# A PEER layer on one core: VectorE's eight heads of selecting without a loop, and a half product after each gate step

**Profile.** The page is one execution under the profiler, slowest core; times in us unless marked ns, Lnnn a source line. Parts: engine busy times, 40 slices in busy tenths (PEclk is TensorE's granted clock), DMA queues, the critical chain, the costliest instruction groups (busy, mean ns, idle before and its releaser), DMA issues. The chain is left out here.

```text
span 4091.9 us, 62946 instructions
## 1 busy us (share of the span) xinstructions
PE 3733.3 (91%) x21687; PEld 3298.7 (81%) x21687; DVE 3030.5 (74%) x5237; ACT 1466.2 (36%) x2548; POOL 1670.7 (41%) x1277
## 2 busy tenths in 40 slices
PE   6999999998899999799888889888886999999997
PEld 5776777775677877698888888888886999999996
DVE  5677777777753413469999999784463999999998
ACT  3455555566543433322222222233342222222222
POOL 2433434443212112025555555632222656566562
PEclk9999999998999999899999999989997999999998
DMA  2111111111343313158888888845448999999995
GB/s 86 44 52 47 52 41 48 47 50 65 123 181 113 113 36 115 53 190 309 307 290 317 316 316 308 320 173 219 167 152 329 387 390 389 387 391 387 388 391 201
DMA packets 316060, 848.09 MB, mean 207 GB/s; under 512 B 28752, under 2 KB 124240, under 8 KB 311888
## 3 DMA queue, kind: packets, MB, share of 16 engines
q1 hardware_dynamic: 202384, 400.92, 28.7%
q0 software_dynamic: 110592, 402.70, 25.9%
q10 hardware_dynamic: 2880, 41.94, 2.5%
HBM read 726.96 MB, written 118.49 MB: 207 GB/s over the span
## 5 line engine op out<-in xcount | busy, mean ns | idle before, releaser
L1922 POOL DMA_INDIRECT join_urow<-in_u_rows,select_row_now x384 | 510.8, 1330 | 510.7 <-issue 244.9
L2652 POOL DMA_INDIRECT spread_vrow<-in_v_rows,spread_row_of x384 | 543.3, 1415 | 379.3 <-DVE spread_y L2723 263.6
L163 PE MATMUL spread_banks<-spread_ahi,spread_vhi 128*128 128x384 f32 (+1 forms) x2048 | 638.0, 312 | 35.7 <-DVE spread_acc L2713 20.9
L163 PE MATMUL select_products<-h_hi,shared_pair_hi 128*128 128x256 f32 (+2 forms) x1728 | 575.6, 333 | 98.5 <-DVE shared_raw_low L1736 89.0
L164 PE MATMUL spread_banks<-spread_alo,spread_vhi 128*128 128x384 f32 (+1 forms) x2048 | 635.1, 310 | 0.0
L165 PE MATMUL spread_banks<-spread_ahi,spread_vlo 128*128 128x384 f32 (+1 forms) x2048 | 634.9, 310 | 0.0
L163 PE MATMUL shared_carry<-shared_wide_hi,shared_w_hi 128*128 128x512 f32 x1408 | 559.4, 397 | 28.6 <-DVE shared_wide_lo L591 11.2
L164 PE MATMUL select_products<-h_lo,shared_pair_hi 128*128 128x256 f32 (+2 forms) x1728 | 569.8, 330 | 2.8 <-issue 2.8
L165 PE MATMUL select_products<-h_hi,shared_raw_low 128*128 128x256 f32 (+2 forms) x1728 | 569.5, 330 | 2.2 <-issue 2.1
L164 PE MATMUL shared_carry<-shared_wide_lo,shared_w_hi 128*128 128x512 f32 x1408 | 554.8, 394 | 0.0
L165 PE MATMUL shared_carry<-shared_wide_hi,shared_w_lo 128*128 128x512 f32 x1408 | 554.4, 394 | 0.0
(11 more groups left out here) (304 smaller groups left out, 6911.9 us busy)
## 6 DMA issues: line engine op xcount, KB each, us to landing
spread_vraw<-in_peer_v SPq DMA_DIRECT2D x128, 512.0 KB
shared_raw<-in_select_pairs SPq DMA_DIRECT2D x104, 512.0 KB
gates<-spread_stage ACTq DMA_DIRECT2D x20, 2048.0 KB, 15.0
spread_act<-gelu_u SPq DMA_DIRECT2D x128, 320.0 KB
spread_graw<-gates SPq DMA_DIRECT2D x128, 320.0 KB
gelu_u<-front SPq DMA_DIRECT2D x92, 320.0 KB, 4.1
shared_w_raw<-in_w_mix SPq DMA_DIRECT2D x56, 512.0 KB, 3.6
join_uraw<-in_peer_u SPq DMA_DIRECT2D x36, 512.0 KB
```

Source lines behind the costliest of these rows:

```text
L163: nc.tensor.matmul(out, whi, xhi, start=(first and i == 0), stop=False)
L1922: nc.gpsimd.indirect_dma_start(picks.slots[s][:], None, u_rows, bass.IndirectOffsetOnAxis(row_now[:, t, j:j + 1], 0)).then_inc(row_loaded[ ...
L2652: nc.gpsimd.indirect_dma_start(v_slots[s][:], None, v_rows, bass.IndirectOffsetOnAxis(row_of[:, par, t, j:j + 1], 0)).then_inc(row_loaded[ ...
```

**Timings so far.**

| what | value |
| --- | --- |
| median of 3 runs | 4106.17 us (4091.32 to 4109.74) |
| the profiled execution | 4093.63 us, span 4091.9 us |
| TensorE busy | 3733.3 us (91%) |
| VectorE busy | 3030.5 us (74%) |
| ScalarE busy | 1466.2 us (36%) |
| GpSimd busy | 1670.7 us (41%) |
| heads of selecting and tail | from about 1690 to 2680 us |
| gate steps and last tiles of u | from about 2680 to 3110 us |
| values | from about 3110 us to the end |

**Task.**

```python
q = (h @ w_pq).reshape(b, s, PEER_HEADS, 2, PEER_HALF)          # 8 heads
sc = jnp.einsum('bshpc,pnc->bshpn', q, sub_keys)                # 2 x 128 keys
top_v, top_i = lax.top_k(sc, PEER_TOPK)                         # 16 of each
cand = (top_v[..., 0, :, None] + top_v[..., 1, None, :]).reshape(...)
best_v, best_i = lax.top_k(cand, PEER_TOPK)                     # 16 of the sums
expert = i1 * PEER_KEYS + i2                                    # a row number below 16384
gate = jax.nn.softmax(best_v, axis=-1)
a = jnp.einsum('bthkd,btd->bthk', u_emb[expert], h_blk)
act = jax.nn.gelu(a) * gate
out = jnp.einsum('bthk,bthkd->btd', act, v_emb[expert])
```

**Change tried.** VectorE's loop over the heads is written out, so that its eight heads are straight code; the other engines keep their loops. The row numbers of a head are made for all three tiles by one operation and then copied into the kept lists, and GpSimd waits for the first of these four instead of all six. In the tail the gates of the last head come ahead of its dots, and the dots are spread over the third to the tenth tile. In the spread phase, for four of the five token tiles, a half product follows every gate step (eight of them), where three came after pairs of steps; the fifth tile stays as it was.

```diff
@@ gpsimd, fetch
                 if k == 0:
-                    pool.wait_ge(rows_made, hd * (2 * GT) + 2 * GT)
+                    pool.wait_ge(rows_made, hd * (GT + 1) + 1)
@@ vector, rows
             def rows(hd):
                 dve.wait_ge(hit_summed, hd + 2)
+                one, two = [res[:, c, ND:NT, ds(hd, 1), :].rearrange("p t a k -> p t (a k)") for c in range(2)]
+                nc.vector.scalar_tensor_tensor(out=row_now[:], in0=one, scalar=float(KEYS), in1=two, op0=ALU.mult, op1=ALU.add
+                                               ).then_inc(rows_made, 1)
+                dve.wait_ge(rows_made, hd * (GT + 1) + 1)
                 for t in range(GT):
-                    one, two = [res[:, c, ND + t, ds(hd, 1), :].rearrange("p a k -> p (a k)") for c in range(2)]
-                    for dst in (row_now[:, t], picks.rows[t][:, ds(hd * K, K)]):
-                        nc.vector.scalar_tensor_tensor(out=dst, in0=one, scalar=float(KEYS), in1=two, op0=ALU.mult, op1=ALU.add
-                                                       ).then_inc(rows_made, 1)
+                    nc.vector.tensor_copy(picks.rows[t][:, ds(hd * K, K)], row_now[:, t]).then_inc(rows_made, 1)
@@ vector, after body
-            heads(dve, body)
+            for hd in range(PH):
+                body(hd, hd == 0, hd == PH - 1)
@@ vector, tail
             for j in range(2 * TAIL_PAIRS):
                 tail_low(j)
-                dots(PH - 1, 4 * j, 4 * j + 4)
                 if j == 1:
                     gates(PH - 1)
+                if j >= 2:
+                    dots(PH - 1, PICKS * (j - 2) // 8, PICKS * (j - 1) // 8)
             turned_low(4)
             turned_low(5)
-            dots(PH - 1, 8 * TAIL_PAIRS, PICKS)
             keep(PH - 1)
@@ spread phase
-        FIRST, BETWEEN = 5, 3
+        FIRST, BETWEEN = 5, (8, 8, 8, 8, 3)
-        REST = 2 * PER[ND - 1] - FIRST - BETWEEN
+        REST = 2 * PER[ND - 1] - FIRST - BETWEEN[ND - 1]
@@ halves and order
-            return every[:FIRST], every[FIRST:FIRST + BETWEEN], every[FIRST + BETWEEN:]
+            return every[:FIRST], every[FIRST:FIRST + BETWEEN[tt]], every[FIRST + BETWEEN[tt]:]
-            for st in range(0, STEPS, 2):
+            for st in range(STEPS):
                 step(tt * STEPS + st)
-                step(tt * STEPS + st + 1)
-                for n, h in between[st // 2:st // 2 + 1]:
+                at = st if BETWEEN[tt] == STEPS else st // 2 if st % 2 else STEPS
+                for n, h in between[at:at + 1]:
                     half(n, h)
```

**Estimate beforehand.** VectorE was taken to bound the selecting heads, the order of work the gate stage. Gains of 20 us (loop), 3 (row numbers, early gates), 27 (gate waits) and some 10 (clock) sum to 60 us: 4046 us, range 4015 to 4085.

**After the run.** New time over old: 0.9906, so faster.

The changed kernel takes 4062.57 us in the median of four runs (4057.99 to 4066.01), against 4101.4 us for the kernel before beside it. The ratio is 0.9906, with a 95% interval of 0.9878 to 0.9934: faster by 38.8 us. The forecast said 4046 us.

A forecast was written before the change was run, and what follows sets the result against it.

The forecast's parts named there:

- 27 of the 33.7 us: Gate stage: TensorE's waits for VectorE's second gate product, 25.1 + 8.6 us, shrink in four of five tiles by 27 us.
- some 10 us more by the clock: Gate stage: TensorE's clock no longer falls in its waits for the gates, a gain of some 10 us.
- 17.0 us of waiting for late tiles of u: Gate stage: the 17.0 us behind the split of late tiles stay, since the gates' store still crowds the loads.
- the loop: 20 us were counted for it: Selecting heads: straight-line code removes most idle time at and behind the back edge, some 4 us in six heads; 20 us counted.
- The 6.8 us of short stalls behind the back edge: Selecting: VectorE's 6.8 us of unexplained waits at the cuts, read as the loop fetching its code again.
- the gates ahead of the last dots: Tail: these gates fill time in which VectorE waits for rows; together with one operation for all row numbers, 3 us gained.
- The strongest way to a slower kernel: Selecting: unrolled code fetched while DMA engines are full stalls three times a head in six heads, costing 94 us; slower 0.05.

**Why the prediction was right in its direction and range, and too high in its size.**

**The main cause is the order of gate steps and half products.** In the gate stage, from the copy of the last dots to the first weighing of values, the forecast was that four of five token tiles would lose 27 of the 33.7 us in which TensorE waited for VectorE's gates, and some 10 us more by the clock, 37 in all. The stage shrank by 36.1 us, from 423.5 to 387.4. The kernel before with this order and nothing else took 4054.69 us against 4089.28, a ratio of 0.9914; the whole change has 0.9906. What TensorE waited for gates fell from 33.7 to 6.7 us, by 27.0. TensorE's busy time fell by another 15.8 us. By the granted clocks of the stage, 0.91 and 0.93, the time at half clock fell from 2 x 0.09 x 423.5 = 76 to 2 x 0.07 x 387.4 = 54 us, which is worth an estimated 11 us; that the clock is in it is shown by the last gate steps of a tile, 3.60 us at 0.50 before and 1.96 us at 1.00 after. What the rest of the 15.8 us is stays open.

**The waits behind the store of the gates stayed, but changed their place.** The forecast left 17.0 us of waiting for late tiles of u as they were. They became 8.1 us, and the wait for a gelu, whose output buffer is held by a transfer of some 19 us beside the store, rose from 8.9 to 24.9 us. The store begins when a tile's gates are done, and only six half products lie between it and the next gate steps now, where there were eleven. So TensorE's idle time fell by 20.3 us and not by the 27.0 of the gates alone, and its busy time by 15.8 and not by 10: that 37 and 36.1 agree so closely is in part luck.

**The term that came out too large is the loop: 20 us were counted for it, and about 11 came.** The heads run from the first row numbers of head 0 to the last ones of head 7. With the loop they took 797.0, 782.0, 781.0 and 783.2 us in four traces, written out 773.8, 772.3, 769.9 and 768.3: the medians are 782.6 and 771.1, 11 us apart. The long waits at the loop's back edge, its jump to the next head, did go, 15.0 us in five, and the forecast read them rightly as the loop fetching its code: in all four traces with the loop each of the five waits holds one instruction packet (a transfer of 8 KB of program code), and a program with VectorE's loop moves 99 packets on that queue over the whole program where one with written-out code moves 87 or 88. Two things were mis-sized. The 6.8 us of short stalls behind the back edge were read as the same; but only two of the 24 short stalls there have an instruction packet beside them, and the three other traces with the loop have none of these stalls, so they belonged to that execution. And a part of what is left turns into waiting for fetched rows, from 1795 to 2560 us 10.2 to 15.5 us in the four traces without the loop, 4.4 to 7.9 us in the four with it. The Trainium skill, in Runtime: NRT & Kernel Launch, section Instruction fetch mechanics, says that a taken branch to code outside the window that the sequencer holds makes it fetch that code before it goes on. The traces agree: 2.9 to 3.2 us of idle time with no other cause and one instruction packet at each of the back edges, in all four traces with the loop, and no such wait in those without. Counted by these waits alone, the gain would have been 15 us.

**In the stages, the early gates cost what the loop won.** The forecast gave the gates ahead of the last dots, with the row numbers, 3 us of gain, since VectorE waits for rows there anyway. But gates wait for ScalarE's exponent, which its program order puts behind weight splits that wait for loads. VectorE stood 21.3 us with rows fetched and unread, and the tail, from the last row numbers to the copy of the last dots, grew from 96.8 to 107.3 us. The changed kernel with dots and gates in the old order had a tail of 95.8 us, and that wait was 4.3. The forecast had read where VectorE waited and not what the moved operation waits for.

**So the sum by stages is 36 + 11 - 11 = 36 us, and 39 were measured, with an interval of 27 to 50.** 60 had been forecast: 37 for the gates, 20 for the loop, 3 for the tail. Neither the 11 us of the heads nor the 11 of the tail shows in a total by itself: the kernel before with the loop written out and nothing else had a ratio of 0.9991 (0.9975 to 1.0008), a gain of 10 us at most, and the change with its tail put back to the old order 0.9924 (0.9900 to 0.9949). They are read from the stages, and that they reach the total in full is not shown.

**The strongest way to a slower kernel did not come about.** Straight code was to stall while it is fetched with the DMA engines full, three times a head. With it VectorE shows 0.3 us of idle time without a cause in the whole select phase, at a DMA share of 0.87 over the heads. The 5.2 us stall in the dots, from which the price came, stands in the first trace of the kernel before alone, and no instruction packet falls into it: it priced something else than a fetch of code. The sum was off as well: 94 us on the forecast's 4046 are 4140 and not 4150.

**The difference of the two first traces misleads.** They differ by 28.1 us, 4091.9 and 4063.8: heads 23 less, tail 10 more, gates 36 less, values (first to last addition) 20 more. Of the 23 some 15, and all of the 20, are chance as far as a second trace of the kernel before tells: it had heads 15 us shorter and values 25 us longer than the first; against it the change is -8 in the heads and -5 in the values.

**What to carry to other kernels.**

Where an engine waits in bursts for a producer that is idle at other times, spread the producer's steps over the work that waits for nothing: here one half product behind each step took out most of the waits and kept the clock up as well. Before an operation is moved ahead, look at what it waits for and where that stands in its own engine's order; 0.3 us of exponent, behind three weight splits that waited for loads, held VectorE up for 21 us. And size a short stall from more than one execution: what two traces of the same code don't share isn't there to be won.

**What the runs showed of the hardware that was not expected.**

The value stage is the same code in all eight traces and took 872 to 897 us. Most of its iterations take 28.0 us; in the first trace of before every second or third one takes about 29, while in the other traces slower ones of 29 to 35 us also come in groups of two to four, one to three such groups a trace, and once one takes 40.2 us. Where the stage took 893 us (the changed kernel) and not 872 (the first trace of before), VectorE waits longer for fetched rows (12.1 us against none) and for the high parts of the values (16.2 against 5.1), TensorE waits for VectorE's additions (15.3 against none), and GpSimd's fetch instructions take longer (1727 ns on average against 1433). What starts such a group is open. It isn't the loop, since the stage took 897 us with and without it.

A loop's back edge on VectorE cost 2.9 to 3.2 us each time, 20 times in four traces, and each time one instruction packet of 8 KB falls into the wait, about 1 us behind its start. Not every standstill without a cause is such a fetch: the one of 5.2 us in the dots has no packet.
